# Fourier mixing over 2048 tokens: a radix-16 split by VectorE, then products over 128 tokens

## The edit

The 16 latent tiles are combined by VectorE into Fourier components over the tile index. For the frequencies that leave remainder r when divided by 16, this gives one real tile (r = 0 and 8) or a pair of tiles for the real and imaginary parts (r = 1, 2, 4, 5, 9, 10 and 13). The remaining remainders follow by mirroring. Each remainder's products run over 128 tokens only, with 128 columns: two products for each of P and Q (one for the real tiles). ScalarE builds the three small tables for this from the first 128 rows of the tables of before; only those rows (256 for the context) are loaded. GpSimd keeps one memset. Both copies, of P and of Q, are ScalarE's. The `combine` operations write with steps of 4, 8 or 16 elements and, for the last 8 jobs, read P and Q interleaved by remainder. The VectorE program sets the `combine` of each job between the steps of the transform. `mix` is as before.

```diff
-        NO, N0, N2 = LAT // 4, LAT // 8 + 1, LAT // 8
-        tab = {
-            "odd": [sb(f"tab_odd{q}", [P, HT, NO]) for q in two],
-            "r0": [sb(f"tab_r0{q}", [P, QT, N0]) for q in two],
-            "r2": [sb(f"tab_r2{q}", [P, QT, N2]) for q in two],
-        }
-        G = sb("half_sums", [P, HT, FW])
+        C4, C8, T8 = float(np.sqrt(0.5)), float(np.sin(np.pi / 8)), float(1 / np.tan(np.pi / 8))
+        NC0 = CTX // 2 + 1
+        HC = P // 2
+        r0 = [sb(f"r0_{q}", [P, CT, LAT // 8 + 1]) for q in two]
+        r2 = [sb(f"r2_{q}", [P, LAT // 8]) for q in two]
+        odd = [sb(f"odd_{q}", [P, LAT // 4]) for q in two]
+        tab4, tab2, tab1 = sb("tab_four", [P, 3, 1, P]), sb("tab_two", [P, 3, 2, P]), sb("tab_one", [P, 3, 4, P])
+        X, G, W = t["F"], sb("half_sums", [P, HT, FW]), sb("quarters", [P, HT, FW])
...
+        x_tile = lambda n: X[:, CT + n, :]
+        Y = {0: (G[:, 2, :], None), 8: (G[:, 3, :], None), 4: (G[:, 4, :], G[:, 5, :]),
+             2: (W[:, 0, :], W[:, 2, :]), 10: (W[:, 1, :], W[:, 3, :]),
+             1: (x_tile(9), x_tile(15)), 9: (x_tile(0), x_tile(4)),
+             5: (x_tile(11), x_tile(13)), 13: (x_tile(8), x_tile(12))}
...
+            jobs.append(("ctx", c, NC0))
         for c in range(FT):
+            jobs.append(((0, 8, 4), c, 257))
         for c in range(FT):
+            jobs.append(((2, 10), c, 256))
         for c in range(FT):
+            jobs.append(((1, 5, 9, 13), c, 512))
...
+            if name == "ctx":
+                return ([(fout[:, c, 0:NC0], r1[:, 0:NC0], r2[:, 0:NC0])],
+                        [(fout[:, c, CTX - 1:CTX // 2:-1], r1[:, 1:NC0 - 1], r2[:, 1:NC0 - 1])])
+            if name == (0, 8, 4):
+                return ([(lat(0, LAT // 2 + 1, 8), r1[:, 0:129], r2[:, 0:129]),
+                         (lat(4, LAT, 16), r1[:, 129:257], r2[:, 129:257])],
+                        [(back(LAT - 8, LAT // 2, 8), r1[:, 1:128], r2[:, 1:128]),
+                         (back(LAT - 4, 0, 16), r1[:, 129:257], r2[:, 129:257])])
+            J = len(name)
+            first, step = name[0], 16 // J
+            n = LAT // step
+            pick = lambda v: v[:, 0:n].rearrange("p (j k) -> p k j", j=J)
+            fold = lambda v: v.rearrange("p (k j) -> p k j", j=J)
+            return ([(fold(lat(first, LAT, step)), pick(r1), pick(r2))],
+                    [(fold(back(LAT - first, 0, step)), pick(r1), pick(r2))])
...
-            sp.dma_start(chan[:], a["k_chan"]).then_inc(chan_loaded, 16)
-            for name, s in (("r0", r0_loaded), ("odd", odd_loaded), ("r2", r2_loaded)):
-                for q, f in enumerate(("cos", "sin")):
-                    sp.dma_start(tab[name][q][:], a[f"k_{f}_{name}"].rearrange("(k p) f -> p k f", p=P)).then_inc(s, 16)
+            for b in two:
+                src = a["w_fmix"][0].rearrange("(c b) i d -> b i c d", b=2)[b]
+                if b == 0:
+                    sp.dma_start(chan[:], a["k_chan"]).then_inc(chan_loaded, 16)
+                    sp.wait_ge(zeroed, 1)
+                sp.dma_start(wblk[b * 64:(b + 1) * 64, :, b * 64:(b + 1) * 64], src).then_inc(chan_loaded, 16)
+            for q, f in enumerate(("cos", "sin")):
+                sp.dma_start(r0[q][:], a[f"k_{f}_r0"][0:CTX].rearrange("(k p) f -> p k f", p=P)).then_inc(r0_loaded, 16)
+            for q, f in enumerate(("cos", "sin")):
+                sp.dma_start(r2[q][:], a[f"k_{f}_r2"][0:P]).then_inc(r2_loaded, 16)
+            for q, f in enumerate(("cos", "sin")):
+                sp.dma_start(odd[q][:], a[f"k_{f}_odd"][0:P]).then_inc(odd_loaded, 16)
...
-            for i in range(HT):
-                pool.wait_ge(g_done, i + 1)
-                nc.gpsimd.tensor_tensor(F[:, CT + HT + i, :], F[:, CT + i, :], F[:, CT + HT + i, :], ALU.subtract)\
-                    .then_inc(d_done, 1)
...
+            def add(out, u, v, done):
+                nc.vector.tensor_tensor(out, u, v, ALU.add).then_inc(done, 1)
+            def sub(out, u, v, done):
+                nc.vector.tensor_tensor(out, u, v, ALU.subtract).then_inc(done, 1)
+            def plus(out, u, scale, v, done):
+                nc.vector.scalar_tensor_tensor(out, u, scale, v, ALU.mult, ALU.add).then_inc(done, 1)
+            def minus(out, u, scale, v, done):
+                nc.vector.scalar_tensor_tensor(out, u, scale, v, ALU.mult, ALU.subtract).then_inc(done, 1)
+            def combine(i):
+                s = i % 2
+                dve.wait_ge(r_done, i + 1)
+                dve.wait_ge(r2_copied, i + 1)
+                direct, mirror = outputs(i, r_ps[0][s], R2[s])
+                for dst, r1, r2 in direct:
+                    nc.vector.tensor_tensor(dst, r1, r2, ALU.subtract)
+                for k, (dst, r1, r2) in enumerate(mirror):
+                    ins = nc.vector.tensor_tensor(dst, r1, r2, ALU.add)
+                ins.then_inc(mixed, 1)
+            for n in range(HT):
+                add(G[:, n, :], x_tile(n), x_tile(n + HT), sums)
+            for n in range(QT):
+                dve.wait_ge(sums, QT + n + 1)
+                add(W[:, n, :], G[:, n, :], G[:, QT + n, :], quarters)
+            for n in range(QT):
+                sub(W[:, QT + n, :], G[:, n, :], G[:, QT + n, :], quarters)
+            U = lambda n: W[:, n, :]
+            V = lambda n: W[:, QT + n, :]
+            dve.wait_ge(quarters, 2 * QT)
+            add(G[:, 0, :], U(0), U(2), pairs)
+            add(G[:, 1, :], U(1), U(3), pairs)
+            sub(Y[4][0], U(0), U(2), y_even)
+            sub(Y[4][1], U(1), U(3), y_even)
+            dve.wait_ge(pairs, 2)
+            add(Y[0][0], G[:, 0, :], G[:, 1, :], y_even)
+            sub(Y[8][0], G[:, 0, :], G[:, 1, :], y_even)
             dve.wait_ge(M_done, 1)
             for q in two:
                 nc.vector.tensor_copy(M[:, 1, q], r_ps[q][1][:].rearrange("p (c d) -> p c d", c=FT)).then_inc(M_copied, 1)
-            dve.wait_ge(d_done, HT)
-            dve.wait_ge(g_done, HT)
-            for i in range(QT):
-                nc.vector.tensor_tensor(F[:, CT + i, :], G[:, i, :], G[:, QT + i, :], ALU.add).then_inc(u_done, 1)
-            for i in range(QT):
-                nc.vector.tensor_tensor(F[:, CT + QT + i, :], G[:, i, :], G[:, QT + i, :], ALU.subtract).then_inc(u_done, 1)
-            def copy_q(i):
-                s, n = i % 2, jobs[i][2]
...
+            combine(0)
+            add(G[:, 6, :], V(1), V(3), pairs)
+            sub(G[:, 7, :], V(1), V(3), pairs)
+            combine(1)
+            dve.wait_ge(pairs, 4)
+            dve.wait_ge(y_even, 4)
+            plus(Y[2][0], G[:, 7, :], C4, V(0), y_two)
+            plus(Y[2][1], G[:, 6, :], C4, V(2), y_two)
+            combine(2)
+            plus(Y[10][0], G[:, 7, :], -C4, V(0), y_two)
+            plus(Y[10][1], G[:, 6, :], -C4, V(2), y_two)
+            combine(3)
+            for n in range(HT):
+                sub(x_tile(HT + n), x_tile(n), x_tile(HT + n), diffs)
+            combine(4)
+            D = lambda n: x_tile(HT + n)
+            dve.wait_ge(diffs, HT)
+            sub(x_tile(2), D(2), D(6), odd_pairs)
+            add(x_tile(6), D(2), D(6), odd_pairs)
+            sub(x_tile(1), D(1), D(7), odd_pairs)
+            add(x_tile(7), D(1), D(7), odd_pairs)
+            sub(x_tile(3), D(3), D(5), odd_pairs)
+            add(x_tile(5), D(3), D(5), odd_pairs)
+            combine(5)
+            dve.wait_ge(odd_pairs, 6)
+            dve.wait_ge(y_two, 4)
+            plus(x_tile(0), x_tile(2), C4, D(0), odd_mid)
+            dve.wait_ge(odd_mid, 1)
+            plus(D(0), x_tile(2), -C4, D(0), odd_mid)
+            plus(x_tile(4), x_tile(6), C4, D(4), odd_mid)
+            dve.wait_ge(odd_mid, 3)
+            plus(D(4), x_tile(6), -C4, D(4), odd_mid)
+            combine(6)
+            plus(G[:, 0, :], x_tile(1), T8, x_tile(3), odd_mid)
+            plus(G[:, 1, :], x_tile(5), T8, x_tile(7), odd_mid)
+            minus(G[:, 6, :], x_tile(7), T8, x_tile(5), odd_mid)
+            plus(G[:, 7, :], x_tile(3), -T8, x_tile(1), odd_mid)
+            combine(7)
+            dve.wait_ge(odd_mid, 8)
+            plus(Y[1][0], G[:, 0, :], C8, x_tile(0), y_odd)
+            dve.wait_ge(y_odd, 1)
+            plus(Y[9][0], G[:, 0, :], -C8, x_tile(0), y_odd)
+            plus(Y[1][1], G[:, 1, :], C8, x_tile(4), y_odd)
+            dve.wait_ge(y_odd, 3)
+            plus(Y[9][1], G[:, 1, :], -C8, x_tile(4), y_odd)
+            combine(8)
+            plus(Y[5][0], G[:, 7, :], -C8, D(0), y_odd)
+            plus(Y[5][1], G[:, 6, :], C8, D(4), y_odd)
+            dve.wait_ge(y_odd, 6)
+            plus(Y[13][0], G[:, 7, :], C8, D(0), y_odd)
+            plus(Y[13][1], G[:, 6, :], -C8, D(4), y_odd)
+            for i in range(9, NJ):
+                combine(i)
...
         def _(act):
+            def build(tab, J, e, up, down, built):
+                for half, (cos, sin) in enumerate((up, down)):
+                    part = slice(half * HC, (half + 1) * HC)
```

(112 more changed lines are left out.)

## The computation

```python
def fourier_mix(f_in, w_fmix):
    B, T, _ = f_in.shape
    f = f_in.reshape(B, T, FNET_GROUPS, FNET_CH).astype(jnp.float32)
    fr = jnp.fft.fft2(f, axes=(1, 3), norm='ortho').real.astype(f_in.dtype)
    return jnp.einsum('btgc,gcd->btgd', fr, w_fmix).reshape(B, T, FNET_W)
```

## The kernel as it stood

| | before |
|---|---|
| time, median of 3 runs | 3034.62 us |
| profiled execution, its own time | 3039.84 us |
| its span | 3038.0 us |
| TensorE busy | 2704.5 us (89%) |
| VectorE busy | 1835.3 us (60%) |
| ScalarE busy | 1472.2 us (48%) |
| GpSimd busy | 1252.9 us (41%) |
| mean granted TensorE clock | 0.927 |

### Profiler output for the unedited kernel

How to read it: one execution, slowest core, us unless ns; L and a number is a source line. 1 busy time by engine, 2 the same in 40 slices (tenths; PEclk the granted TensorE clock), 3 DMA queues, 4 the chain that set the end, 5 groups by cost and what they waited for, 6 DMA issues and landing times. The chain is left out here.

```text
span 3038.0 us, 48585 instructions
## 1 busy us (share of the span) xinstructions
PE 2704.5 (89%) x14043; PEld 2168.7 (71%) x14043; DVE 1835.3 (60%) x3350; ACT 1472.2 (48%) x2641; POOL 1252.9 (41%) x1157
## 2 busy tenths in 40 slices
PE   6999697999999999999999979980489999999991
PEld 3899555577868786877787868870368888888880
DVE  2444324777767776777677744338846566565643
ACT  2444112477767776777677732221045444454432
POOL 0333300477767776777677723222011212212214
PEclk8999798799989999999999989985589999999995
DMA  6222300000000000000000033322067677676737
GB/s 201 69 66 71 108 1 24 21 20 21 20 22 20 21 20 22 20 21 20 22 20 21 20 119 112 118 99 56 0 193 205 163 193 194 160 211 173 179 103 271
DMA packets 252641, 259.77 MB, mean 86 GB/s; under 512 B 20848, under 2 KB 214496, under 8 KB 252192
## 3 DMA queue, kind: packets, MB, share of 16 engines
q1 hardware_dynamic: 231344, 207.66, 22.3%
q0 software_dynamic: 10752, 38.05, 6.1%
q10 hardware_dynamic: 10352, 11.81, 1.1%
HBM read 201.59 MB, written 56.07 MB: 85 GB/s over the span
## 5 line engine op out<-in xcount | busy, mean ns | idle before, releaser
L129 POOL TENSOR_TENSOR probT_lo<-probT,probT_hi 128x512 fp32r<-128x512 f32 x640 | 819.1, 1286 | 367.3 <-ACT probT_hi L1283 316.7
L1095 DVE TENSOR_REDUCE chunk_max<-A_ps 128x1 f32<-128x512 f32 x664 | 457.2, 690 | 276.5 <-PE A_ps L1087 253.4
L1280 ACT ACTIVATE probT<-S_ps 128x512 f32<-128x512 f32 x640 | 382.6, 598 | 295.2 <-PE S_ps L1195 260.0
L1339 DVE TENSOR_TENSOR sum_ps<-sum_ps,probT 128x512 f32<-128x512 f32 x608 | 419.6, 690 | 0.4
L1283 ACT CAST probT_hi<-probT 128x512 fp32r<-128x512 f32 x640 | 397.1, 621 | 20.4
L2003 POOL DMA_INDIRECT s_acc<-ys,idx x48 | 86.1, 1794 | 519.2 <-DVE ys L2117 519.2
L1207 PE MATMUL O_ps<-probT_hi,v_hi_lo 128*128 128x512 f32 x640 | 271.5, 424 | 20.7 <-ACT kpeT L1265 17.9
L1087 PE MATMUL A_ps<-k_hi,q_hi 96*128 96x512 f32 x664 | 271.9, 413 | 9.8 <-DVE k_lo L129 7.6
L1193 PE MATMUL S_ps<-q_hi,k_hi 97*128 97x512 f32 x640 | 263.0, 411 | 5.9 <-issue 5.3
L1209 PE MATMUL O_ps<-probT_lo,v_hi_lo 128*128 128x512 f32 x640 | 256.5, 401 | 4.0 <-POOL probT_lo L129 3.8
L1194 PE MATMUL S_ps<-q_lo,k_hi 96*128 96x512 f32 x640 | 258.1, 403 | 0.0
(11 more groups left out here) (341 smaller groups left out, 6159.4 us busy)
## 6 DMA issues: line engine op xcount, KB each, us to landing
w_piece<-in_w_e_gate SPq DMA_DIRECT2D x64, 512.0 KB, 6.2
w_piece<-in_w_e_up SPq DMA_DIRECT2D x64, 512.0 KB, 7.4
w_piece<-in_w_e_down SPq DMA_DIRECT2D x64, 512.0 KB, 6.6
kpeT<-in_w_mod SPq DMA_DIRECT2D x32, 512.0 KB, 4.2
s_rows<-row SPq DMA_DIRECT2D x18, 520.0 KB, 2.9
s_acc<-kpeT SPq DMA_DIRECT2D x18, 512.0 KB, 2.6
z<-s_acc SPq DMA_DIRECT2D x18, 512.0 KB, 7.3
wm<-in_w_mod SPq DMA_DIRECT2D x8, 1024.0 KB, 11.8
```

Of the source, the lines that this page charges most:

```text
L129: return eng.tensor_tensor(lo, src, hi.bitcast(F32), ALU.subtract)
L1095: nc.vector.reduce_max(mx[:, i, c:c + 1], A_ps[s % 2][:], AX.X).then_inc(max_done, 1)
L1280: nc.scalar.activation(prob[s % RING][:], S_ps[s % 2][:], ACT.Exp, scale=SCALE).then_inc(exp_done, 1)
L1339: ins = nc.vector.tensor_tensor(sum_ps[:], sum_ps[:], prob[s % RING][:], ALU.add)
```

## Expected

VectorE was to replace TensorE as the Fourier stage's limit: 57 us to the last residues plus a 20 us tail make 77 us, 48 shorter; less 2 us given back, a 46 us gain, 2989 us (range 2977 to 3003).

## Measured

The edit saved 1.5% of the run time.

The changed kernel took 2993.34 us (median of 4, 2981.20 to 2995.18) against 3034.75 us before (median of 4, 3034.16 to 3042.55). The ratio is 0.9849, with a 95% interval of 0.9819 to 0.9880. The same kernel measured once more, beside 13 executions of the kernel before, gave 0.9832 (0.9811 to 0.9852). Predicted were 2989 us.

The account below looks back on a forecast made before the run.

Parts of the forecast that it names:

- The main cause: Fourier stage: TensorE bounds most of its 125 us, with 512-column products at 0.51 us each; the change removes nearly all.
- the gain reaches the end whole: After the Fourier stage: every later stage waits for it, so the 46 us gained reach the end of the kernel.
- Up to the last residues: Fourier stage, start until the last residues are ready: about 57 us, ending at 399 us, with VectorE as the limit.
- The 58 VectorE operations: Fourier stage, before the last residues: 58 operations of 128x512 on VectorE at 0.62 us each, 36 us.
- The stalls: Fourier stage, before the last residues: 10 us while TensorE needs the channel products and ScalarE builds tables ahead of its copies.
- the nine combines: Fourier stage, placed among the transform operations: about 9 us, at 0.3 to 0.6 us an operation.
- the last four jobs and their combines: Fourier stage after the last residues: 16 small products a job, 2.6 us plus 1 to 2, 20 us in all.
- The way to a slower kernel: Fourier stage: strided, in-place or scaled VectorE operations at 1.41 us, transform 82 us, kernel about 3038 us; chance of slower 0.02.
- 26 us of stalls and combines: Fourier stage, in the slower case: added to the 82 us transform and the 20 us tail.
- the forecast's own terms: Fourier stage, before the last residues: channel matrix copies 1.3 us, nine combines about 9 us, stalls 10 us.
- The 2 us set aside for a colder clock: Context attention, after the Fourier stage: it may start on a colder clock, so 2 us of the gain are given back.

## Looking back

### Why the prediction was right, and where it was wrong

The kernel took 2993.3 us where 2989 us were forecast, in a range of 2977 to 3003 us. Over all its executions here, eight of them, the median is 2991.1 us, against 3037.7 us for 25 of the kernel before: 46.6 us less, and 46 us were forecast. That the two figures nearly meet is in part luck: the stage itself lost 51.7 us where 48 were forecast, and the medians gained 5 us less than the stage where 2 were set aside.

**The main cause.** The change is faster because TensorE has far fewer columns to stream in the Fourier stage, which it bounded before: busy 110 of 125.6 us. The stage now takes 73.9 us. The kernel before, with nothing changed but that its latent products ran over one tile of 128 tokens (the one-tile kernel), lost 68.3 us of the stage, against 69 us that the removed products cost at their measured pace. The whole 51.7 us that the change took off the stage are TensorE's work: it was busy 109.7 us there before and 58.0 after, and idle 15.9 us in both. (The idle time is the same mainly by two opposite changes: its wait at the start of the stage fell from 9.6 to 3.7 us, and its waits for VectorE and ScalarE grew from 4.3 to 8.9.) The forecast named this cause. It also said that the gain reaches the end whole, and this is shown only roughly, as the last paragraph of this section says.

**The size of the stage.** Forecast were 77 us, and 73.9 were measured, by two errors that nearly cancel.

- *Up to the last residues 57 us were forecast, and it took 46.6.* The 58 VectorE operations that turn the tiles into Fourier components cost 36 us, as said. The stalls were put at 10 us, and VectorE stood idle for 3.4; the nine combines (the operations that write the output) were put at 9 us, and took 6.1.
- *For the last four jobs and their combines 20 us were forecast, and it took 27.3.* This is the step that failed. It took the 32 records of the channel products, which make the channel matrices at the start, for 32 products, 0.16 us each, and so a job's 16 products for 2.6 us. The code issues 16 products there, and each is two records. At the full clock a product of 128 columns takes 0.223 us and a job's 16 take 3.57 us, with 1.72 us more for its two mixes, the products with the channel matrices. In the same way the 0.51 us read for a 512-column product was that of a record; a product takes 0.86 us. Of the 7.3 us that were missing, 3.9 are the four jobs' products at the full clock, 1.7 the first job's products, which ran mostly at 1.2 GHz (5.27 us and not 3.57), and the rest lies nearly all in the mixes.

**Which engine limits the stage after.** The forecast said VectorE, up to the last residues. That is true only by some 6 us. With all 58 transform operations left out of the changed kernel the stage took 67.7 us, 6.2 us less, and not some 30. With every residue product (the 128-token products of the change) issued twice it took 95.2 us, 21 us more for 28.5 us of work. With one product in place of two for each pair of tiles it took 66.7 us, and all that it gained lay behind the last step of the transform. So TensorE's work hides most of the transform: ahead of that step TensorE was busy 34 us of 46.6, and VectorE 43. The forecast added up VectorE's work there and never TensorE's.

**The same arithmetic from the other side.** The one-tile kernel's stage was 57.3 us, 16.6 us less than the changed one's. The changed kernel has 128 residue products of 0.223 us, 28.5 us, where the one-tile kernel has 8 of 0.86 and 16 of 0.43 us, 13.8 us; that is 14.7 us, and the transform shows with 6.2. ScalarE got the channel matrices 10.3 us into the stage and not 14.8, which gives 4.5 back. The sum is 16.4 us. This is worked out, not a run of its own. The earlier start goes with the loads: the changed kernel issues the load of `w_fmix`, from which the channel matrices are made, ahead of its table loads, which are smaller, and each of its two transfers landed after 2.5 us and not 6.6. Which of the two, order or size, brings it was not tested.

**What did not come.** The way to a slower kernel, with every VectorE operation at 1.4 us as beside GpSimd, did not happen: the sums took 0.61 us each, and four scaled, in-place operations 2.73 us. Its sum also set 26 us of stalls and combines where the forecast's own terms give 20 (1.3, 9 and 10); with 20 that kernel would have ended some 3 us below the time before, and not above it. The kernel before with its differences moved from GpSimd to VectorE took the same time as before (ratio 1.0007), so that contention was no part of the gain either. The 2 us set aside for a colder clock in context attention were not needed: the clock of its first 52.5 us was lower, 0.84 against 0.87, but from its first operation to the first score product of latent attention it took 67.7 us before and 66.5 after.

**What remains open within some 10 us.** The profiled execution gained 58.6 us in its span and the medians beside it 41.4, with the same stage. Latent attention, untouched by the change, took from 1213.8 to 1224.1 us in these traces at equal work, with a mean granted clock of 0.97 to 0.96. That is where two executions of one kernel differ; no run here shows what makes the clock differ. The medians leave 2912 us outside the stage before the change and 2917 after it, and from 2907 to 2919 us in the five kernels made for the experiments. Whether the change itself has a part in these 5 us is not shown.

### What to carry to other kernels

Before a duration from the trace is multiplied by a count from the code, count the records that the code's own calls left: here a float32 product is two, and the price of a product is the distance between the starts of two products, 0.86 us for 512 columns and 0.22 us for 128. When a change takes work off the limiting engine and gives less to another, add up both engines' work in each part of the stage afterwards, and test with one run that leaves the new work out: here 36 us of it were worth 6. A contended operation that ends before something else is ready, as the sums beside GpSimd did, is no gain to be had.

### What the runs showed of the hardware

Below 128 columns a float32 product got no cheaper. From the changed kernel's timeline at the full clock:

```profile
360.59 0.63 PE L932 MATMUL fps_P<-r,half_sums 128*128 128x65 f32 x4
361.04 0.40 PE L939 MATMUL fps_P<-tab_four,half_sums 128*128 128x128 f32 x2
361.28 0.39 PE L940 MATMUL fps_P<-tab_four,half_sums 128*128 128x128 f32 x2
```

The first entry is two products, of 65 and of 64 columns, in 0.45 us, 0.225 us each; the next is one of 128 columns in 0.24 us. With 256 columns it was 0.43 us. Weight loads took 0.19 us a record at the full clock whatever the columns, which may be what sets the floor; no run tried it.

VectorE's combine of 512 elements writing every fourth float32 took 1.09 us (and read PSUM in steps of 128 elements), while the one before, writing every second, took 0.69 us. With 256 elements at every fourth it was 0.62 us before, and at every eighth 0.63 us after, against 0.42 us for a dense copy of the same size out of PSUM. The Trainium skill, SBUF — State Buffer, section Door 1: The DMA port swizzle, says that SBUF has lines of 16 bytes and that accesses need at least two hits on a line for full bandwidth. With a step of two float32 a line is hit twice, with four or eight once, and these rows agree: a step of 2 was free (0.69 us for 512 elements, as for a dense copy), and 4 and 8 cost alike. The same passage says that four float32 can be strided for free; where that is read as a step of four, these rows differ and decide.

VectorE's 128x512 float32 additions took 1.41 us each beside GpSimd's subtractions and 0.61 us alone (with the subtractions moved to VectorE and the table loads kept, too), and GpSimd's own took 1.6 us each in that company.
